# Joint exponentials and logarithms for both stick-breaking heads, and another order of VectorE's and TensorE's work in the attention rounds

**Profile.** How to read it: one execution, slowest core, us unless ns; L and a number is a source line. 1 busy time by engine, 2 the same in 40 slices (tenths; PEclk the granted TensorE clock), 3 DMA queues, 4 the chain that set the end, 5 groups by cost and what they waited for, 6 DMA issues and landing times.

```text
span 1921.7 us, 18118 instructions
## 1 busy us (share of the span) xinstructions
PE 1647.6 (86%) x5264; PEld 910.3 (47%) x5264; DVE 1280.2 (67%) x3065; ACT 513.1 (27%) x1285; POOL 884.0 (46%) x718
## 2 busy tenths in 40 slices
PE   8798898899998898888898798789789878887776
PEld 6686776788886443333333233333333333333322
DVE  8756656623338777667776676776667776777767
ACT  3443434311112232222222232222222222222222
POOL 4343527577766444434444433443444344334341
PEclk9899999999999999999999999999999999999999
DMA  6111111223336999999999999999999999999995
GB/s 223 45 62 59 66 46 57 93 100 115 131 129 263 422 419 423 422 423 423 422 424 422 423 423 423 419 423 423 417 410 423 422 420 421 411 423 416 417 413 237
DMA packets 94252, 602.99 MB, mean 314 GB/s; under 512 B 10720, under 2 KB 12128, under 8 KB 27232
## 3 DMA queue, kind: packets, MB, share of 16 engines
q0 software_dynamic: 73728, 536.90, 67.2%
q1 hardware_dynamic: 20448, 65.21, 9.5%
HBM read 599.97 MB, written 2.10 MB: 313 GB/s over the span
## 4 chain that ended last, share of the span: by engine, by line
DMA 43%; PE 35%; DVE 11%; issue 6%; ACT 3%; POOL 1%; SPq 0%; DVEq 0%; POOLq 0%; ACTq 0%
DMA region_a<-in_uv,ids 31%; PE bank L1086 11%; DMA rows_m<-in_uv,ids 6%; PE bank L673 6%; PE bank L675 5%; PE bank L674 5%; DMA rows_x<-in_uv,ids 5%; DVE region_a L1898 2%; PE bank L1057 2%; ACT region_b L1323 1%; PE bank L717 1%; POOL region_a L591 1%; PE bank L745 1%; DVE region_b L1496 1%; PE bank L985 1%
## 5 line engine op out<-in xcount | busy, mean ns | idle before, releaser
L1086 PE MATMUL bank<-region_a,region_b 128*128 128x512 f32 x1360 | 652.3, 619 | 133.1 <-ACT region_b L1323 132.5
L591 POOL DMA_INDIRECT region_a<-in_uv,ids x340 | 359.1, 1056 | 492.2 <-PE bank L1086 413.0
L1898 DVE CUSTOM_DVE_ANT_0 region_a<-region_a,oT 128x1024 f32<-128x1024 f32 x340 | 416.4, 1227 | 227.4 <-DMA region_a<-in_uv,ids 226.5
L1086 PEld LDWEIGHTS bank<-region_a,region_b 128*128 128x128 f32 x1360 | 254.6, 195 | 503.3 <-issue 263.8
L1323 ACT ACTIVATE region_b<-const,act_w 128x128 f32<-128x128 f32 x510 | 176.8, 394 | 815.3 <-DVE act_w L1833 815.3
L1086 PE MATMUL bank<-rows_x,region_b 128*128 128x512 f32 x344 | 173.5, 640 | 46.7 <-ACT region_b L1323 46.7
L1086 PE MATMUL bank<-rows_m,region_b 128*128 128x512 f32 x344 | 169.7, 630 | 28.8 <-ACT region_b L1323 28.7
L673 PE MATMUL bank<-xT_hi,w_hi 128*128 128x512 f32 x416 | 168.8, 406 | 7.9 <-DVE xT_lo L1430 6.2
L536 POOL TENSOR_SCALAR w_hi<-region_a 128x1024 fp32r<-128x1024 f32 x63 | 72.4, 1149 | 222.4 <-PE bank L675 179.9
L675 PE MATMUL bank<-xT_hi,w_lo 128*128 128x512 f32 x416 | 163.9, 394 | 0.0
L674 PE MATMUL bank<-xT_lo,w_hi 128*128 128x512 f32 x416 | 163.6, 393 | 0.0
(11 more groups left out here) (255 smaller groups left out, 2110.5 us busy)
## 6 DMA issues: line engine op xcount, KB each, us to landing
region_a<-in_w_mix SPq DMA_DIRECT2D x35, 512.0 KB, 3.2
region_a<-in_w_gate SPq DMA_DIRECT2D x24, 512.0 KB, 5.8
region_b<-in_w_query SPq DMA_DIRECT2D x8, 1024.0 KB, 9.0
region_a<-in_w_out SPq DMA_DIRECT2D x15, 512.0 KB, 3.3
region_b<-in_w_br SPq DMA_DIRECT2D x24, 256.0 KB, 2.6
region_a<-in_uv,ids POOLq DMA_INDIRECT x340, 18.2
region_b<-in_xT SPq DMA_DIRECT2D x8, 256.0 KB, 5.7
region_a<-in_x SPq DMA_DIRECT2D x2, 1024.0 KB, 7.4
```

Source lines behind the costliest of these rows:

```text
L591: pool.indirect_dma_start(row_slot(n), None, uv_d, bass.IndirectOffsetOnAxis(ap=ids[:, t, e:e + 1], axis=0)).then_inc(row_loaded[n % RING] ...
L1086: mm = pe.matmul(VSUM[t % 2][c][:, :], diag[:, n % RING, :], row_slot(n)[:, D + c * 512:D + (c + 1) * 512], start=(e == 0), stop=(e == TOP ...
L1898: ins = dve.tensor_tensor_reduce(row_slot(n)[:, 0:D], row_slot(n)[:, 0:D], x1[:, t, :], 1.0, 0.0, ALU.mult, ALU.add, hid[:, t, e:e + 1])
```

**Starting point.**

| | before |
|---|---|
| PE busy | 1647.6 us (86%) |
| PE weight load busy | 910.3 us (47%) |
| VectorE (DVE) busy | 1280.2 us (67%) |
| ScalarE (ACT) busy | 513.1 us (27%) |
| GpSimd (POOL) busy | 884.0 us (46%) |
| mean DMA rate | 314 GB/s |

**Reference program.**

```python
proj = h @ w_in                        # sb q,k,v; df q,k,v; mx q
# stick-breaking attention, 8 heads of 64
z = (q @ k.T) * scale
log_beta = log_sigmoid(z)
log_one_minus = where(causal, log_sigmoid(-z), 0.0)
rest = cumsum(log_one_minus, reverse=True) - log_one_minus
a = where(causal, exp(log_beta + rest), 0.0);  o_sb = a @ v
# differential attention, 4 heads of 2 x 64; q and k rotated over the first 16 of 64 columns
df_q, df_k = apply_partial_rotary(df_q, cos, sin), apply_partial_rotary(df_k, cos, sin)
p = softmax(where(key_pos <= qpos, df_q @ df_k.T * scale, -inf))
o_df = rms_norm((p[:, :, 0] - lam * p[:, :, 1]) @ df_v)
# memory cross-attention, 4 heads of 128, over 256 memory tokens
mem_k, mem_v = split(mem @ w_mem_kv);  o_mx = softmax(mx_q @ mem_k.T * scale) @ mem_v
# gates, merge, output projection, layer norm, then the expert network (128 of 16384 experts
# a token) and a second layer norm
```

**Change tried.** ScalarE takes the absolute value of each block of scores right after copying it, and then both exponentials and both logarithms one behind the other (`softlogs`), in place of one head's three steps and later the other's. Absolute values and exponentials of the second head go to another buffer (`exp_in`). VectorE rotates the keys before the first softplus; the norm of the differential head and the scaling of its transpose move into the stick part of the following round, as does TensorE's transpose. ScalarE's rounding of the rotated parts comes after its stick weights. The loop body is now sum, softmax part, stick part, with the first stick part ahead of it.

In the first round TensorE computes the scores in pieces within unit 3 (the fourth projection). The high part of the memory is rounded by ScalarE, not VectorE, and the split follows unit 1. The angles are computed later, and the first rotations come in the stick part.

```diff
--- before.py
+++ after.py
@@ -210,6 +210,8 @@
 
         sb_lo = [at_offset(f"sb_lo{j}", [P, T], F32R, region_b_at + 4 * (soft_log_at + CAUSAL + j * T)) for j in range(2)]
         assert 2 * T <= CAUSAL
+
+        exp_in = [soft_log[0], softplus[1]]
 
         mergedT_hi = at_offset("mergedT_hi", [P, FT, T], F32R, region_b_at)
         mergedT_lo = at_offset("mergedT_lo", [P, FT, T], F32R, region_b_at + 4 * FT * T)
@@ -843,27 +845,26 @@
                                 [o_hi[b][:, k], o_lo[b][:, k]], start=(k == 0), stop=(k == ROUNDS - 1))
                 mm.then_inc(branch_done, 1)
 
+            def scores_between(i, u):
+
+                if u == 3:
+                    z_blocks(i, 0)
+                for kb in range(NT):
+                    project(i, u, part_=(2 * kb, 2 * kb + 2))
+                    if kb < NT - 1:
+                        z_blocks(i, kb + 1)
+
             def opening(i):
 
-                z_blocks(i, 0)
-                project(i, 4)
                 if isinstance(i, int) and i == 0:
+                    scores_between(i, 3)
+                    project(i, 4)
                     project(i, 5)
-                    z_blocks(i, 1)
-                    project(i, 6, part_=(0, 2))
-                    z_blocks(i, 2)
-                    project(i, 6, part_=(2, 4))
-                    z_blocks(i, 3)
-                    project(i, 6, part_=(4, KD))
                 else:
-                    project(i, 5, part_=(0, 2))
-                    z_blocks(i, 1)
-                    project(i, 5, part_=(2, 4))
-                    z_blocks(i, 2)
-                    project(i, 5, part_=(4, 6))
-                    z_blocks(i, 3)
-                    project(i, 5, part_=(6, KD))
-                    project(i, 6)
+                    z_blocks(i, 0)
+                    project(i, 4)
+                    scores_between(i, 5)
+                project(i, 6)
                 project(i, 7)
 
             def softmax_part(i, ahead):
@@ -903,12 +904,15 @@
                     pe.wait_ge(o_split, NB)
                     branch_matmuls(0, 0)
 
+                    turn_normed(i)
+
+            def turn_normed(i):
                 pe.wait_ge(normed_ready, i + 1)
                 for t in range(NT):
                     mm = pe.transpose(TURN[0][:, t * P:(t + 1) * P], df_on[:, t * P:(t + 1) * P], ident)
                 mm.then_inc(turned, 1)
 
-            def stick_part(i):
+            def stick_part(i, normed=None):
 
                 stick_block(i, 0, 0)
                 stick_block(i, 0, 1)
@@ -922,17 +926,20 @@
                 project(i, 11)
                 stick_block(i, 1, 2)
                 stick_block(i, 1, 3)
-                stick_sum(i)
-
-            for u in range(4):
+                if normed is not None:
+                    turn_normed(normed)
+
+            for u in range(3):
                 project(0, u)
             pe.wait_ge(const_loaded, 16 * CONST_LOADS)
             pe.wait_ge(sums_ready, 1)
             opening(0)
+            stick_part(0)
             with pe.Fori(0, ROUNDS - 1) as i:
-                stick_part(i)
+                stick_sum(i)
                 softmax_part(i, True)
-            stick_part(ROUNDS - 1)
+                stick_part(i + 1, i)
+            stick_sum(ROUNDS - 1)
             softmax_part(ROUNDS - 1, False)
 
 
@@ -1144,15 +1151,24 @@
                     act.wait_ge(z_ready, i * 2 * NT + 2 * kb + a + 1)
                     act.activation(sb_aT[a][:, OFF[kb]:OFF[kb] + WIDTH[kb]], SOFT[a][:, 0:WIDTH[kb]],
                                    ACT.Copy).then_inc(z_copied, 1)
-
-            def softlog(i, a):
-
-                act.wait_ge(z_copied, i * 2 * NT + 2 * (NT - 1) + a + 1 + 2)
-                act.activation(soft_log[a], sb_aT[a], ACT.Abs).then_inc(act_step, steps.add())
+                act.wait_ge(z_copied, i * 2 * NT + 2 * kb + 2 + 2)
+                for a in range(2):
+                    c = slice(OFF[kb], OFF[kb] + WIDTH[kb])
+                    ins = act.activation(exp_in[a][:, c], sb_aT[a][:, c], ACT.Abs)
+                if kb == NT - 1:
+                    ins.then_inc(act_step, steps.add())
+
+            def softlogs():
+
                 act.wait_ge(act_step, steps.value())
-                act.activation(soft_log[a], soft_log[a], ACT.Exp, scale=-1.0).then_inc(act_step, steps.add())
+                for a in range(2):
+                    act.activation(exp_in[a], exp_in[a], ACT.Exp, scale=-1.0).then_inc(act_step, steps.add())
+                    if a == 0:
+                        first = steps.value()
+                act.wait_ge(act_step, first)
+                act.activation(soft_log[0], exp_in[0], ACT.Ln, bias=one).then_inc(softlog_ready, 1)
                 act.wait_ge(act_step, steps.value())
-                act.activation(soft_log[a], soft_log[a], ACT.Ln, bias=one).then_inc(softlog_ready, 1)
+                act.activation(soft_log[1], exp_in[1], ACT.Ln, bias=one).then_inc(softlog_ready, 1)
 
             def stick_weights(i, a, kb):
                 n = a * NT + kb
@@ -1171,13 +1187,12 @@
                                accum_out=expsum[:, c:c + 1]).then_inc(score_used, 1)
 
             def round_(i, ahead):
-                softlog(i, 1)
-                round_df(i, 0)
-                round_df(i, 1)
                 for kb in range(NT):
                     stick_weights(i, 0, kb)
                 for kb in range(NT):
                     stick_weights(i, 1, kb)
+                round_df(i, 0)
+                round_df(i, 1)
                 for t in range(NT):
                     softmax_exp(i, t, 0)
                     softmax_exp(i, t, 1)
@@ -1191,7 +1206,7 @@
                 if ahead:
                     for kb in range(NT):
                         save_z(i + 1, kb)
-                    softlog(i + 1, 0)
+                    softlogs()
                 else:
                     act.activation(ln_warm[:, :], one, ACT.Ln)
                 act.wait_ge(df_out_done, i * NT + NT)
@@ -1207,22 +1222,23 @@
 
             round_sb(0, 0)
             round_sb(0, 1)
+            act.wait_ge(memT_loaded, 16)
+            act.activation(memTs[0], memT_raw, ACT.Copy).then_inc(memT_rounded, 1)
             act.wait_ge(const_loaded, 16 * CONST_LOADS)
-
-            act.wait_ge(angle_ready, 1)
-            act.activation(rope_sin, rope_r, ACT.Sin).then_inc(sines_ready, 1)
             act.sem_inc(score_used, 2)
             act.sem_inc(z_copied, 2)
             act.wait_ge(memT_split, 1)
             for kb in range(NT):
                 save_z(0, kb)
+            softlogs()
+            act.wait_ge(angle_ready, 1)
+            act.activation(rope_sin, rope_r, ACT.Sin).then_inc(sines_ready, 1)
             act.wait_ge(angle_ready, 2)
             act.activation(rope_cos, rope_k, ACT.Sin).then_inc(sines_ready, 1)
             act.wait_ge(lam_ready, 1)
             act.activation(lam_e[:, :], lam_s[:, :], ACT.Exp).then_inc(lam_exp, 1)
-            softlog(0, 0)
             with act.Fori(0, ROUNDS - 1) as i:
-                steps.enter(i, 4 + 2)
+                steps.enter(i, 3 + 2)
                 round_(i, True)
                 steps.leave(ROUNDS - 1)
             round_(ROUNDS - 1, False)
@@ -1404,10 +1420,11 @@
                 then(dve.stream_shuffle(df_turned[j], df_raw[j], PARTNER))
                 then(dve.tensor_tensor(df_turned[j], df_turned[j], rope_sin, ALU.mult))
 
-            def add_turned(j):
-                raw = df_raw[j]
-                then(dve.tensor_tensor(raw, raw, rope_cos, ALU.mult))
-                dve.tensor_tensor(raw, raw, df_turned[j], ALU.add).then_inc(roped, 1)
+            def by_cosine(j):
+                then(dve.tensor_tensor(df_raw[j], df_raw[j], rope_cos, ALU.mult))
+
+            def sum_turned(j):
+                dve.tensor_tensor(df_raw[j], df_raw[j], df_turned[j], ALU.add).then_inc(roped, 1)
 
             def rest_of_df(i, j):
                 dve.wait_ge(df_rounded, i * 2 + j + 1)
@@ -1459,29 +1476,31 @@
                 then(dve.tensor_scalar(k, k, ROUND_MAGIC, None, ALU.add))
                 then(dve.tensor_scalar(k, k, -ROUND_MAGIC, None, ALU.add))
 
-            def rest_of_turn(j):
+            def first_products(j):
                 k, r = (rope_cos, rope_r) if j == 0 else (rope_cos, rope_k)
                 then(dve.scalar_tensor_tensor(r, k, -PI_A, angle, ALU.mult, ALU.add))
                 then(dve.scalar_tensor_tensor(r, k, -PI_B, r, ALU.mult, ALU.add))
+
+            def last_product(j):
+                k, r = (rope_cos, rope_r) if j == 0 else (rope_cos, rope_k)
                 then(dve.scalar_tensor_tensor(r, k, -PI_C, r, ALU.mult, ALU.add))
                 if j == 1:
                     then(dve.tensor_scalar(r, r, TWO_PI / 4, None, ALU.add))
                 dve.tensor_scalar(r, r, PI_TOP, -PI_TOP, ALU.min, ALU.max).then_inc(angle_ready, 1)
 
-            whole_turns(0)
             unit(0, 1)
-            rest_of_turn(0)
-            unit(0, 2)
-
```

(90 more changed lines are left out.)

**After the run.** The edit saved 0.62% of the run time.

The changed kernel took 1910.76 us, median of five runs (1908.66 to 1913.86), beside 1923.54 us for the kernel before. The ratio is 0.9938, with a 95% interval of 0.9927 to 0.9949, so it is faster by 0.5 to 0.7%. The profiled execution has a span of 1908.8 us, 12.9 us less than before.

A forecast was written before the change was run, and what follows sets the result against it. It took TensorE as nearly full except for one hole a round, with VectorE late in the later rounds. 1923.5 - 19 (three later rounds) - 3.5 (first round) = 1901 us, 8 times in 10 between 1894 and 1911.

The forecast's parts named there:

- The key rotation fills VectorE's idle 8.4 us and TensorE's 6 us hole closes: Later three rounds: 3 to 4 us of rotation goes into VectorE's idle time; TensorE's wait for the score additions closes.
- The second logarithm comes some 7 us earlier, and so the additions come earlier: Later rounds: both exponentials share one table, the second logarithm comes some 7 us earlier, the additions about 6 us earlier.
- 6 to 6.5 us for each of three rounds, 19 us: Later three rounds: gain from the closed 6 us hole, plus perhaps 0.5 us from a higher granted clock.
- long steps: Slow side: VectorE's long steps, such as a 2.71 us rotation sum, land in the gap; end near 1929 us; slower: 0.04.
- Nothing behind the rounds should take it back: After the rounds: no loss expected, since the gates and the gathers follow the last round's end.
- 3 to 4 us in the first round, as VectorE is busy all through it: First round: only this gain, VectorE being busy 8.66 of 8.80 us, its work mostly just reordered.
- the scores coming earlier: First round: TensorE's scores come some 8 us earlier.
- the 8.21 us hole: First round: TensorE's wait for the first softplus parts, which should go.
- The feared wait of TensorE inside the fourth projection for the memory split: First round: TensorE would wait a few us there, one reason for counting only 3 to 4 us.

**Why the prediction was right in direction and too large in size.**

The main cause of the gain is the place of the keys' rotation. In each of the three later rounds VectorE had idled 3.38 us while it waited for the first logarithm, and later rotated the keys ahead of the additions that TensorE waited 6 us for. With the rotation alone moved into that gap in the kernel before, the three rounds took 235.5 us in place of 247.3, and the kernel 0.9946 of its time (0.9930 to 0.9963), beside 0.9938 (0.9927 to 0.9949) with the whole change.

- **"The key rotation fills VectorE's idle 8.4 us and TensorE's 6 us hole closes": the hole closed, but only 3.38 of the 8.4 us could be filled.** The waits of 19.4 us for the additions in the three later rounds fell to none, and the changed kernel with the rotation moved out again took 1919.59 us. The other 5.06 us of the idle time ended not with the logarithm but with TensorE's projection of the keys themselves; this wait is still there, at 5.84 us. The rotation was counted as 3 to 4 us of work and took 4.3, one multiplication of it 2.11 us in place of 0.69, so it ran past the end of the gap.
- **"The second logarithm comes some 7 us earlier, and so the additions come earlier": the first half is true, the second doesn't follow.** Counted from the sum ahead of it, the second logarithm is ready 7.7 us earlier. But in the changed kernel it is ready at 132.7 us and VectorE gets to it at 141.04. With ScalarE's old order put back in the changed kernel the later rounds took 236.0 us beside 233.2, a difference no larger than between two profiles of the same rounds, and VectorE still never waited for the second logarithm in them. ScalarE's part alone in the kernel before made it slower, 1929.80 us: the first logarithm comes behind two exponentials, about 0.5 us later, and the softplus behind it took 6.6 us in place of 4.5.
- **"6 to 6.5 us for each of three rounds, 19 us": too large, they gave 4.7 us each, 14.1 us.** This is the term of the sum that was mis-sized most. The additions that TensorE had waited for came 4.7 us earlier, not about 6. The forecast took VectorE's steps at the length that they had before. Moved, the first softplus began 1.4 us after its logarithm (132.91 beside 131.48, both from the timelines) and took 7.5 us in place of 4.5, beside GpSimd's weight splits. TensorE then waited 2.7 us ahead of the first stick block, where it had not waited before. With GpSimd's subtractions cut to an eighth, the same softplus took 4.7 us, TensorE's wait was gone, the three rounds took 219.1 us, and the kernel 1889.27 us. The Trainium skill says in "SBUF — State Buffer", "Who interferes with whom", that a VectorE instruction with two SBUF inputs contends with a GpSimd instruction that reads SBUF, and in "SBUF: two separate sides" that whichever of the two starts first has the shared ports for its whole instruction. The trace agrees: the softplus sum, of two SBUF inputs, took 2.33 us when it began 0.34 us behind a GpSimd step and ended 1.34 us behind that step's end, and 1.49 without one. The forecast had named long steps only as a way to the slow side; they were there in part, and should have stood in the sum.
- **"Nothing behind the rounds should take it back": wrong, by some 3.8 us.** From the last round's sum to the first gather the kernel took 267.7 us in place of 263.9. Half of it, 1.9 us, lies in the last softmax part (45.0 us in place of 43.1). There VectorE was busy 27.8 us in place of 22.8 on nearly the same instructions, as GpSimd's splits of the outputs, some 17 us in one go, had begun 7.5 us ahead of the last round's sum and now begin 0.6 us behind it. Two things hold them back: the weight splits ahead of them end only at 310.1, as the hole that was closed had given GpSimd time, and the scaled transpose of the heads that they split, which the change moved to the end of the stick part, is done only at 310.65. In the kernel with ScalarE's part alone, which kept its holes, they still began 7.8 us ahead of the sum, and this part took 44.1 us; in the six profiles in which they began with the sum or up to 1.1 us behind it, it took 45.0 to 47.0. The other 1.9 us lie in the merge (222.7 us in place of 220.8), and they go with the granted clock: in the 20 us behind the wait ahead of it the clock was 0.91, where it was 1.00 before. Over all eight profiles this stretch took 222.2 to 222.7 us in the four with 0.91 or 0.92 there, and 220.8 to 221.2 in the four with 1.00. No kernel with the output splits moved or cut was measured, so their part in the first 1.9 us is argued from these profiles, and what sets the clock there stays open.
- **"3 to 4 us in the first round, as VectorE is busy all through it": right in size (4.1 us), wrong in how it came.** The forecast saw the scores coming earlier and the 8.21 us hole going. The hole went, but two others came, so that TensorE waited 0.8, 2.7 and 3.9 us for VectorE ahead of the first round's sum. With the scores put back to their old place the first round's sum came at 76.1 us, beside 76.9, and the kernel took 1911.55 us. So the early scores are not what gave the 4.1 us. With the old order on ScalarE put back the sum came at 81.3, as VectorE then idled 5.51 us for the second logarithm; with ScalarE's part alone in the kernel before it came at 78.1, beside 81.0. So the joint logarithms bear on the gain, and the new order on VectorE needs them. What that order brings by itself, no run shows. The feared wait of TensorE inside the fourth projection for the memory split did not show: between 7 and 36 us its waits were too short to stand in the list.

The sum as measured on the profiles is 4.1 + 14.1 - 3.8 - 1.5 = 12.9 us, where 22.5 were forecast.

**What to carry to other kernels.**

Ask of each idle stretch what ended it: here 5.06 of 8.4 us ended with the very data that the moved step needs, so the moved step could not fill them. A gap that can be filled is worth its length only if what follows it is not pushed beside GpSimd's steps. Look at what GpSimd does in the microseconds into which the delayed steps will fall, and take their long form from the trace in the sum. A result that is made earlier brings nothing where the engine that uses it is already behind, and it can cost: here two exponentials ahead of the first logarithm made the kernel slower until VectorE had something else to do. When a hole is closed, ask which other engine had caught up in it; here GpSimd had, and its work then fell beside the next stage, though what that cost is argued and not measured alone.

**What the runs showed of the hardware that was not expected.**

- The same VectorE step has several lengths by what runs on GpSimd: the rounding of 128x1280 took 0.83, 1.56 or 2.92 us, the softplus sum of 128x1280 took 1.49, 2.33 or 3.06 us. In the changed kernel each long one ended a fixed time behind the end of the GpSimd step that ran when it began: the sums 1.34 us (135.24 behind 133.90) and 1.35 us (144.10 behind 142.75), the rounding 0.69 us (138.19 behind 137.50), each about 0.14 us less than the step's short length. So they look like short steps that waited until GpSimd's step was over. GpSimd's subtraction in turn took 3.52 us beside the first sum, 2.39 alone.
- Cutting GpSimd's subtraction for 27 weight blocks, for none of which TensorE is seen to wait, gave 21.5 us (1910.76 to 1889.27), more than the whole change: 6.1 us in the first round (76.9 to 70.8) and 14.1 us in the later three (233.2 to 219.1).
- Rounds with the same instructions and nearly the same waits took 77.2 us at a mean granted clock of 1.00 or 0.98 (TensorE busy 71.06 and 72.66 us) and 78.7 us at 0.98 (72.56 us), so neither clock nor busy time tells them apart. A round's length is not sharper than about 1.5 us in one profile.
- A table load took 1.28 us in every place. The Trainium skill gives about 1283 ns for it in "ScalarE: Activation LUTs", "What ACT_TABLE_LOAD costs"; the trace agrees. Fewer of them brought nothing in the later rounds, where ScalarE is idle anyway.
